# Hybrid attention and recurrence layer on eight cores: probabilities as the stationary operand, and gelu as one ScalarE function

## What was changed

The value product takes 128 probability columns as the stationary operand and 65 columns of values (64 and one of ones) as the moving one, so the output has queries on the partitions; up to eight matmuls replace two. The result is divided there by a 128 x 4 reciprocal and transposed on TensorE, four transposes per pair of heads, and ScalarE copies it to OT. The values are stored with 65 columns instead of 128 and once per block instead of four times. Gelu is ScalarE's own function, in the feed-forward part over groups of 4, 4, 4, 4, 3 and 3 channel pairs, whose first halves are all computed ahead of the second halves, and in the recurrent gate over two channels' tiles. There are six buffers for first halves instead of two, the product moves from GpSimd to VectorE, and the scheduler's table of durations has a lower floor for a matmul (0.035 for 0.06) and knows the four tables. The sample rows' gelu stays as it was. VTAP = False leaves the first taps on ScalarE.

```diff
+NACA = 6
+VTAP = False
+GROUPS = [range(0, 4), range(4, 8), range(8, 12), range(12, 16), range(16, 19), range(19, 22)]
+UPL = [(j, s) for g in GROUPS for s in range(2) for j in g]
...
+SETS = {AF.Exp: (0,), AF.Tanh: (0, 3), AF.Sqrt: (1,), AF.Ln: (2,), AF.Gelu_apprx_tanh: (3,)}
...
-        return self.op(max(0.06, nfree(rhs) / 2400.0 + 0.003), 0.17)
+        return self.op(max(0.035, nfree(rhs) / 2400.0 + 0.003), 0.17)
...
-    vs_s = dscr("vs_s", [NH, 128, NTILE, 128])
+    vs_s = dscr("vs_s", [NH, 128, NTILE, 65])
...
     # recurrent gate
-                        q.e.activation(out=GS[n % 2][:], in_=PS[banks.of("rg", n)], func=AF.Square
+                    for n in (m - 1, m):
+                        q.e.activation(out=GS[n % 2][:], in_=PS[banks.of("rg", n)], func=AF.Gelu_apprx_tanh
...
     # end of a head, VectorE
-                    q.e.reciprocal(out=DEN[:], in_=DEN[:]).then_inc(*A_dve.mark("rc", k, h))
+                q.e.reciprocal(out=d[:], in_=d[:]).then_inc(*A_dve.mark("rc", k, h))
...
+                q.e.tensor_tensor(out=ON[h // 2 % 2][:, :, h % 2 * 64:h % 2 * 64 + 64], in0=o[:, :, 0:64], in1=bcol(d[:], 64),
+                                  op=ALU.mult).then_inc(*A_dve.mark("on", k, h))
...
     # value products
-            q.e.matmul(PS[a][:, l0:512], VS[i % 3][:, tt, :], PT[m % 3][:, 0:n0], start=u == 0, stop=False)
-            q.e.matmul(PS[a][:, l1:512], VS[i % 3][:, tt + 1, :], PT[m % 3][:, n0:n0 + n1], start=False,
-                       stop=u == 4 * k + 3).then_inc(*A_av.mark("v", k, h, u))
+            for x, (off, lo) in enumerate(((0, l0), (n0, l1))):
+                for s in range(lo // 128, 4):
+                    o_ = off + s * 128 - lo
+                    i_ = q.e.matmul(PS[a][:, s * 65:s * 65 + 65], PT[m % 3][:, o_:o_ + 128], VS[i % 3][:, 2 * u % 8 + x, :],
+                                    start=(u, x, s) == (0, 0, 0), stop=(u - 4 * k - 2, x) == (s // 2, s % 2),
+                                    skip_group_check=True)
+                if x == 0:
+                    yield a_prio(k, h, u)
+            i_.then_inc(*A_av.mark("v", k, h, u))
...
+                for s in range(4):
+                    i = q.e.transpose(PSB[t][:, s * 128:(s + 1) * 128], ON[p % 2][:, s, :], IDB[:, :])
...
     # feed-forward gelu, ScalarE
-            q.e.activation(out=GF[j % 2][:], in_=ACA[j % 2][:], func=AF.Square).then_inc(*G_act.mark("sq", k, j))
...
-            q.e.activation(out=GF[j % 2][:], in_=GF[j % 2][:], func=AF.Tanh,
-                           scale=GC1 * GC2).then_inc(*G_act.mark("th", k, j))
+            for g in GROUPS:
+                for j in g:
+                    q.wait_ge(*T_dve.at("c3" if k == NOWN - 1 else "c2", k, j, 0))
+                for j in g:
+                    a = ac_of(k, j, 0)
+                    q.e.activation(out=a[:], in_=a[:], func=AF.Gelu_apprx_tanh).then_inc(*G_act.mark("g", k, j))
...
-            q.e.tensor_tensor(out=ACB[j % 2][:], in0=ACB[j % 2][:], in1=ACA[j % 2][:],
-                              op=ALU.mult).then_inc(*G_pool.mark("ab", k, j))
...
-            q.e.scalar_tensor_tensor(out=HT[:, j, :], in0=GF[j % 2][:], scalar=1.0, in1=ACB[j % 2][:], op0=ALU.add,
-                                     op1=ALU.mult).then_inc(*G_dve.mark("h", k, j))
+                q.e.tensor_tensor(out=HT[:, j, :], in0=ac_of(k, j, 0)[:], in1=ac_of(k, j, 1)[:],
+                                  op=ALU.mult).then_inc(*G_dve.mark("h", k, j))
```

More of the change, by code:

```diff
@@ L28 @@
 ND = 80
+NACA = 6
+VTAP = False
+GROUPS = [range(0, 4), range(4, 8), range(8, 12), range(12, 16), range(16, 19), range(19, 22)]
+UPL = [(j, s) for g in GROUPS for s in range(2) for j in g]
+UPOS = {x: i for i, x in enumerate(UPL)}
 GC1 = 0.044715
@@ L102, in wait_ge, with __init__ @@
             self.e.wait_ge(sem, value)
+SETS = {AF.Exp: (0,), AF.Tanh: (0, 3), AF.Sqrt: (1,), AF.Ln: (2,), AF.Gelu_apprx_tanh: (3,)}
 class Timed:
-    __slots__ = ("occ", "lat", "size", "incs")
-    def __init__(self, occ, lat, size):
-        self.occ, self.lat, self.size, self.incs = occ, lat, size, []
+    __slots__ = ("occ", "lat", "size", "table", "incs")
+    def __init__(self, occ, lat, size, table=None):
+        self.occ, self.lat, self.size, self.table, self.incs = occ, lat, size, table, []
     def then_inc(self, sig, key):
@@ L132, in wait_ge, with op @@
         self.items.append((sig, key))
-    def op(self, occ, lat=0.06, size=0):
-        o = Timed(occ, lat, size)
+    def op(self, occ, lat=0.06, size=0, table=None):
+        o = Timed(occ, lat, size, table)
         self.items.append(o)
@@ L147, in activation @@
         d = 0.095 + nfree(in_) / 1200.0 + 0.093 * ptr + (0.19 if accum_out is not None else 0.0)
[L148 to L152, removed]
+        return self.op(d, 0.09, table=SETS.get(func))
     def copy(self, out, in_):
@@ L221, in plan @@
     owner = {}
+    table = 0
     def fetch(th):
@@ L290, in plan @@
                 continue
+            if it.table and table not in it.table:
+                table = it.table[0]
+                t += 1.4
             t += it.occ
@@ L406, in build_program @@
     KP = [sb("KP%d" % i, [128, 512], BF16) for i in range(2)]
-    VX = [sb("VX%d" % i, [128, 8, 128], BF16) for i in range(2)]
+    VX = sb("VX", [128, 8, 4, 65], BF16)
     PTH = sb("PTH", [128, 512], BF16)
@@ L425, in build_program @@
     KX = [sb("KX%d" % i, [128, 1024], BF16) for i in range(3)]
-    VS = [sb("VS%d" % i, [128, 8, 128], BF16) for i in range(3)]
-    OSB = sb("OSB", [128, 512], F32)
-    DEN = sb("DEN", [128, 512], F32)
+    VS = [sb("VS%d" % i, [128, 8, 65], BF16) for i in range(3)]
+    ON = [sb("ON%d" % i, [128, 4, 128], BF16) for i in range(2)]
+    DEN = [sb("DEN%d" % i, [128, 4], F32) for i in range(2)]
     OT = sb("OT", [128, 4, 512], BF16)
-    ACA = [sb("ACA%d" % i, [128, 512], F32) for i in range(2)]
+    ACA = [sb("ACA%d" % i, [128, 512], F32) for i in range(NACA)]
     ACB = [sb("ACB%d" % i, [128, 512], F32) for i in range(2)]
-    GF = [sb("GF%d" % i, [128, 512], F32) for i in range(2)]
     HT = sb("HT", [128, NPAIR, 512], BF16)
@@ L478, in build_program @@
     R_act, R_pool, R_dve, R_pe = [sig("R_" + n) for n in ("act", "pool", "dve", "pe")]
[L479 removed]
+    A_qk, A_av, A_tr, A_act, A_dve = [sig("A_" + n) for n in ("qk", "av", "tr", "act", "dve")]
     F_pe, F_act, F_pool, F_dve = [sig("F_" + n) for n in ("pe", "act", "pool", "dve")]
[L481 removed]
+    T_act, T_dve, G_act, G_dve = [sig(n) for n in ("T_act", "T_dve", "G_act", "G_dve")]
     D_pe, D_act, D_pool, D_dve = [sig("D_" + n) for n in ("pe", "act", "pool", "dve")]
@@ L535, in C_gp @@
             q.e.tensor_copy(out=CKVB[:, j, 256:257], in_=FLAG)
[L536 to L539, removed]
+        q.e.memset(vx_ones(), 1.0).then_inc(*C_pool.mark("v1"))
         q.wait_ge(*C_pool.at("v1"))
[L541 to L544, removed]
+        q.e.tensor_scalar(out=vx_ones(), in0=vx_ones(), scalar1=FLAG, scalar2=1.0, op0=ALU.mult,
+                          op1=ALU.mult).then_inc(*C_pool.mark("v"))
         yield -8.0
@@ L580, in build_program @@
     CASTS = ([("o", n_, c_) for n_ in range(4) for c_ in range(2)] +
-             [("u", j_, s_) for j_ in range(NPAIR) for s_ in range(2)] +
+             [("u", j_, s_) for j_, s_ in UPL] +
              [("d", n_, c_) for n_ in range(4) for c_ in range(6)])
@@ L700, in K_sp @@
                 yield at_p(b, 0.55 + 0.03 * p)
[L701 to L708, removed]
+            if b == 1:
+                q.wait_ge(*K_pool.at("one"))
+            q.wait_ge(*K_act.at("vx", 4 * b + 3))
+            q.e.dma_start(out=vs_s[:, :, 4 * b:4 * b + 4, :].rearrange("h p s d -> p h (s d)"),
+                          in_=VX[:].rearrange("p h s d -> p h (s d)")).then_inc(*W_vs.mark(b))
+            yield at_p(b, 0.9)
         q.wait_ge(*K_pool.at("krb", NBLK - 1))
@@ L830, in K_gp @@
                 q.wait_ge(*K_pe.at("ho", 0))
-                q.wait_ge(*W_vs.at(2))
-                q.wait_ge(*W_vs.at(3))
+                q.wait_ge(*W_vs.at(0))
                 q.e.memset(CKVB[:, :, 256:257], 1.0)
-                for i in range(2):
-                    i_ = q.e.memset(vx_ones(i), 1.0)
-                i_.then_inc(*K_pool.mark("one"))
+                q.e.memset(vx_ones(), 1.0).then_inc(*K_pool.mark("one"))
                 yield at_p(0, 1.0)
@@ L1503, in R_mm @@
                     q.wait_ge(*L_wr.at(w))
-                    p = banks.take(q, ("rg", n), o, [(R_dve, ("g2", n))])
+                    p = banks.take(q, ("rg", n), o, [(R_act, ("gs", n))])
                     for k in range(8):
@@ L1514, in R_mm @@
             if c == 0:
-                p = banks.take(q, ("rg", 64), ONE, [(R_dve, ("g2", 64))])
+                p = banks.take(q, ("rg", 64), ONE, [(R_act, ("gs", 64))])
             else:
@@ L1582, in Ae_scalar @@
         for k in range(NOWN):
-            for h in range(8):
-                r = slice(64 * (h % 2), 64 * (h % 2) + 64)
-                if 8 * k + h >= 2:
```

(118 more changed lines are left out.)

165 lines of the change are left out of this document (53 added, 112 removed).

## The computation

```python
def mla_block(q_lat, q_rope, c_kv, k_rope, q_pos, k_pos):
    s = (einsum("bqhr,bkr->bhqk", q_lat, c_kv) + einsum("bqhe,bke->bhqk", q_rope, k_rope)) * SCALE
    s = where(k_pos // 64 <= q_pos // 64, s, NEG)
    p = softmax(s, axis=-1)
    return einsum("bhqk,bkr->bqhr", p, c_kv)

    # attention group: o_mla = o_lat @ w_uv, per head 64 wide
    # recurrent group
    h = linear_scan(a, u, h0)
    o_rg = h * jax.nn.gelu(rg_gate)                       # 512 channels
    x = x + concatenate([o_mla, o_rg], -1) @ w_out
    # gated feed-forward part, FF_DIM = 2816
    up = rmsnorm(x, norm_ffn_g) @ w_ffn_up
    upc = b_ffn_conv + sum over k of shifted(up, k) * w_ffn_conv[k]     # 3 taps
    x = x + (jax.nn.gelu(upc[..., :FF_DIM]) * upc[..., FF_DIM:]) @ w_ffn_down
```

## Baseline

| | us |
|---|---|
| median of 3 runs | 3088.19 (3084.06 to 3088.67) |
| span of the profiled execution, slowest core (its own time is not listed) | 3050.7 |
| spans of the 8 cores | 3035.4 to 3050.7 |
| TensorE matmuls busy | 2657.9 (87%) |
| ScalarE busy | 2164.7 (71%) |
| VectorE busy | 1983.1 (65%) |
| GpSimd busy | 723.5 (24%) |
| chain that ended last, by engine | PE 64%, ACT 10%, issue 8%, DMA 7%, DVE 6% |

### One profiled run, no edit

The page is one execution under the profiler, slowest core; times in us unless marked ns, Lnnn a source line. Parts: engine busy times, 40 slices in busy tenths (PEclk is TensorE's granted clock), DMA queues, the critical chain, the costliest instruction groups (busy, mean ns, idle before and its releaser), DMA issues.

```text
span 3050.7 us, 57652 instructions; the slowest of 8 cores (3035.4 to 3050.7 us)
## 1 busy us (share of the span) xinstructions
PE 2657.9 (87%) x15784; PEld 1439.4 (47%) x15784; DVE 1983.1 (65%) x3295; ACT 2164.7 (71%) x3204; POOL 723.5 (24%) x1368
## 2 busy tenths in 40 slices
PE   3454878999899999999999999999999699999896
PEld 1222433464355545654455444654446355546545
DVE  2564878967886787568754777446854335666585
ACT  2454667666876897689866998679996578886453
POOL 4313244322222122122301222012220112221232
PEclk8787989999999999999999999999999899999898
DMA  9758687567456655575457465574555666667753
GB/s 169 160 123 144 156 172 169 156 174 192 140 152 187 179 169 153 151 221 165 144 163 214 148 180 151 153 223 135 161 152 143 155 166 154 153 193 220 226 153 127
DMA packets 342990, 507.04 MB, mean 166 GB/s; under 512 B 114268, under 2 KB 144796, under 8 KB 341976
## 3 DMA queue, kind: packets, MB, share of 16 engines
q1 hardware_dynamic: 324680, 474.40, 55.2%
q0 software_dynamic: 18000, 28.94, 7.5%
HBM read 475.38 MB, written 78.25 MB: 181 GB/s over the span
## 4 chain that ended last, share of the span: by engine, by line
PE 64%; ACT 10%; issue 8%; DMA 7%; DVE 6%; POOL 3%; SPq 1%; ACTq 0%; DVEq 0%; POOLq 0%
PE PSA L1843 14%; PE PSA L1862 9%; PE PSA L1633 7%; PE PSA L1634 6%; PE PSA L1566 6%; PE PSA L1567 6%; ACT PT L1577 4%; PE PSA L1821 3%; PE PSA L1481 3%; DMA XT<-xp 2%; DMA kn_s<-KP 1%; POOL ACB L1938 1%; PE PSA L1201 1%; PE PSA L983 1%; PE PSA L1506 1%
## 5 line engine op out<-in xcount | busy, mean ns | idle before, releaser
L1577 ACT ACTIVATE PT<-PSA 128x1024 bf16<-128x1024 f32 (+2 forms) x1152 | 1107.8, 991 | 351.2 <-PE PSA L1567 319.2
L1843 PE MATMUL PSA<-XN2T,WF 128*128 128x512 bf16 x2816 | 679.7, 382 | 17.2 <-DVE ACA L1910 4.5
L1633 PE MATMUL PSA<-PT,VS 128*128 128x512 bf16 (+1 forms) x1152 | 433.8, 378 | 96.5 <-ACT PT L1577 76.1
L1566 PE MATMUL PSA<-QT,KX 128*128 128x512 bf16 (+1 forms) x1152 | 434.6, 378 | 64.7 <-ACT PT L1577 59.2
L1843 PEld LDWEIGHTS PSA<-XN2T,WF 128*128 128x128 bf16 x2816 | 272.2, 98 | 352.3 <-issue 48.6
L1938 POOL TENSOR_TENSOR ACB<-ACB,ACA 128x512 f32<-128x512 f32 x176 | 254.6, 1447 | 748.9 <-DVE ACB L1910 676.4
L1567 PE MATMUL PSA<-QT,KX 128*128 128x512 bf16 (+2 forms) x1152 | 428.7, 372 | 0.0
L1634 PE MATMUL PSA<-PT,VS 128*128 128x512 bf16 (+2 forms) x1152 | 427.5, 372 | 0.0
L1862 PE MATMUL PSA<-WF,HT 128*128 128x256 bf16 x2816 | 349.7, 274 | 8.9 <-DVE ACB L1905 6.0
L1862 PEld LDWEIGHTS PSA<-WF,HT 128*128 128x128 bf16 x2816 | 274.8, 98 | 86.0 <-issue 13.2
L1633 PEld LDWEIGHTS PSA<-PT,VS 128*128 128x128 bf16 x1152 | 113.2, 98 | 261.8 <-issue 189.9
(11 more groups left out here) (313 smaller groups left out, 4163.4 us busy)
## 6 DMA issues: line engine op xcount, KB each, us to landing
WF<-wup_s SPq DMA_DIRECT2D x352, 256.0 KB, 3.1
VS<-vs_s SPq DMA_DIRECT2D x288, 256.0 KB, 3.7
WF<-wdn_s SPq DMA_DIRECT2D x160, 256.0 KB, 3.4
KX<-kn_s SPq DMA_DIRECT2D x288, 128.0 KB, 3.2
KX<-kr_s SPq DMA_DIRECT2D x288, 128.0 KB, 3.5
XT<-xp SPq DMA_DIRECT2D x64, 512.0 KB, 6.1
WR<-wrgx_s SPq DMA_DIRECT2D x68, 256.0 KB, 4.9
vs_s<-VX SPq DMA_DIRECT2D x64, 256.0 KB, 3.5
```

Of the source, the lines that this page charges most:

```text
L1566: q.e.matmul(PSP[p][:, 0:n0], KX[i % 3][:, tt * 128:(tt + 1) * 128], QT[:, h, l0:512], start=True, stop=True)
L1577: q.e.activation(out=PT[m % 3][:, 0:n0 + n1], in_=PSP[banks.of("s", k, h, u)][:, 0:n0 + n1], func=AF.Exp, scale=SCALE).then_inc(*A_act.mar ...
L1633: q.e.matmul(PS[a][:, l0:512], VS[i % 3][:, tt, :], PT[m % 3][:, 0:n0], start=u == 0, stop=False)
L1843: i = q.e.matmul(PS[p], WF[w % 5][:, c * 128:(c + 1) * 128], XN2T[:, c, :], start=c == 0, stop=c == 7)
```

## A guess before measuring

The prediction took TensorE to bound the kernel where the change acts. TensorE saves about 197 us, of which 70% is counted: 3088 - 138 = 2950 us, range 2880 to 3040.

## Measured

The kernel now needs 4.6% less time.

| | before | after |
|---|---|---|
| median, us | 3088.43 (4 runs) | 2945.14 (4 runs) |
| ratio, with 95% interval | | 0.9538 (0.9472 to 0.9604) |
| profiled execution: its own time, us | not listed | 2933.36 |
| its span on the slowest core, us | 3050.7 | 2932.3 |
| spans of the 8 cores, us | 3035.4 to 3050.7 | 2902.4 to 2932.3 |

The changed kernel is 4.6% faster: 143 us by the medians, where 138 were forecast.

A forecast was written before the change was run, and what follows sets the result against it.

The forecast's parts named there:

- What bounds the middle: From 1500 to 1800 us TensorE bounds: its matmuls are busy 283.65 of 300 us, ScalarE 240.44.
- The price of a small matmul: In the value products, weight loads hide: 8,832 matmuls streaming 65 columns at 30 ns are 265 us of TensorE.
- The way to the other side: Weight-load bursts slow to 60 ns per matmul, TensorE gains 60 us, table loads stop exps: about 3150 us; slower, chance 0.10.
- The products of before: Old value products on TensorE: 2,208 blocks of 512 probability columns, a few narrower, 0.21 us each, about 470 us.
- ScalarE's balance: Squares or Tanhs (112 us), about 20 in gates, 18 of copies go; 128 table loads (164 us) come; stays near 2,180 us.
- The share of ScalarE in the middle: ScalarE, at 80% before the change, climbs to about 86%.
- The share that shows: Of the 197 us that come off TensorE, 70% is counted in the kernel's time: 138 us.
- the three probability buffers: Between ScalarE's exps and TensorE, three buffers barely cover the exps that table loads delay; no size of its own.
- VectorE and GpSimd: VectorE loses a multiply per pair and the wide reciprocals, GpSimd its products; neither bounds the middle.

## Looking back

### Why the prediction was right

The main cause is shown: the value products now stream 65 columns instead of 128 for every 128 probability columns of a key tile, which takes about 190 us off TensorE, the engine that bounds the middle of the kernel. With the products widened to 128 moving columns and the same other work, in an order that the scheduler laid out anew, the kernel took 1.011 of the time of before instead of 0.954. With the attention half of the change alone and gelu left as it was, it took 0.9543, the same as the whole change at 0.9538 within their intervals.

Point by point:

- What bounds the middle. The prediction said TensorE, with ScalarE at 80%. That holds: with 63 columns put back into each of the 8,832 products, 232 us at 2.4 GHz, the kernel was 177 us slower.
- The price of a small matmul. It said 30 ns with the weight load hidden, read from bursts of 8 and 24 matmuls in the trace of before. The changed kernel holds 31 ns at the full clock over its 8,832: 274 us instead of about 470. The way to the other side, 60 ns each, did not come. The products of before were misread as 2,208 with a few narrower ones; the trace has 2,304, whose columns make 2,208 full widths, so the 470 us stand.
- ScalarE's balance. It said Squares, Tanhs and copies go (150 us), 128 table loads come (164 us), and ScalarE stays near 2,180 us. Measured: 2171.8 us, with 113 more loads of 1283 ns than before (145 us), so the passes that went were worth 138: both terms were some 10% too large, and their errors cancel. The share of ScalarE in the middle was put at 86% and is 87% (260.23 of 300 us from 1500 to 1800 us), but it is as high, 261.81 us, in the kernel with old gelu, and 235.99 us with gelu's loads and 128 moving columns, so it is the shorter TensorE work and not the table loads that fills ScalarE there.
- The share that shows. It counted 70% of 197 us. This was a judgement from ScalarE's load, not a sum, so that 138 us lie this near to 143 is in part luck. Measured: 143 us of about 188 (470 less 274, and less some 8 for the transposes), 76%, and the widened products gave 76 to 83%. The prediction let the table loads explain a part of what does not show. But even with gelu left as it was, 0.0457 of the time came off, 141 us, so about a quarter of TensorE's saving is lost without any gelu load. The waits name a part of it: the value products waited 76 us for exps before and 87 us in that kernel (112 us in the changed one). And the gelu half gives and takes: with Tanh in gelu's place, the same order and otherwise the same instructions but 113 table loads less, the kernel took 0.9331 of the time of before, so the loads cost 64 us (give or take 23). The rest of the gelu half (fewer passes on ScalarE and VectorE, GpSimd's product gone, six buffers) gave about as much (0.9543 to 0.9331 is 65 us); which of these did it was not isolated. Nor was it tested whether the three probability buffers, which the prediction held to be scarce, set that share.
- Not foreseen: the granted clock. It went from 0.956 to 0.961 on the eight cores to 0.938 to 0.951. From 2100 to 2400 us it read 0.98 before and 0.93 after, where matmuls were busy 280 us before and 261 after: it fell where TensorE sat idle more. Not all of it is the change's doing: cores 0 to 3 also stood at a granted clock of 0.81 for 139 to 174 us of this execution, cores 4 to 7 (0.945 to 0.951) never. The kernel with old gelu has no such stretch. Its cores stood at 1.2 GHz for 303 to 344 us, those of before for 236 to 268. On the mean that is 62 us more at half rate, which by this estimate costs up to 31 us, a large part of the quarter that does not show. No run isolated it.
- VectorE and GpSimd. It said that neither bounds the middle. The kernel with old gelu has 170 us more on VectorE and 264 us more on GpSimd and runs in the same time; as table loads differ there too, this bounds their effect only together with the loads'.

How a table load costs time is seen on ScalarE of the changed kernel (start and length in us):

```profile
1751.07 1.02 ACT L1539 ACTIVATE PT<-PSA 128x1024 bf16<-128x1024 f32 x1 [0.51 <-PE PSA L1529]
1752.12 1.28 ACT L1926 ACT_TABLE_LOAD   x1
1753.41 2.19 ACT L1926 ACTIVATE ACA<-ACA 128x512 f32<-128x512 f32 x4
1755.62 1.28 ACT L1539 ACT_TABLE_LOAD   x1
1756.91 1.02 ACT L1539 ACTIVATE PT<-PSA 128x1024 bf16<-128x1024 f32 x1
```

and on TensorE at the same moment:

```profile
1752.35 0.41 PE L1596 MATMUL PSA<-VS,PT 128*128 128x65 bf16 x8
1752.60 0.38 PE L1528 MATMUL PSA<-QT,KX 128*128 128x512 bf16 x1
1752.82 0.38 PE L1529 MATMUL PSA<-QT,KX 128*128 128x512 bf16 x1
1753.03 3.62 PE L1820 MATMUL PSA<-XN2T,WF 128*128 128x512 bf16 x16
1758.08 0.40 PE L1596 MATMUL PSA<-VS,PT 128*128 128x65 bf16 x8 [1.43 <-ACT PT L1539]
```

The exp before the group ends at 1752.09 us and the next one starts at 1756.91: 4.8 us without one, of which 2.56 are the two table loads. TensorE first lives on what is at hand, a batch of value products, a pair of score matmuls and sixteen up projections. At 1756.65 it has run out and waits 1.43 us for the exp. Read so, a load costs a part of its length and not all because the order puts other matmuls under it, but not always enough; this is one group of 48, and the share itself is known only from the timed runs. The loads follow the gelus and precede the exps with no gap of their own (1755.60 to 1755.62, and 1756.90 to 1756.91). The Trainium skill ("ScalarE: Activation LUTs", section "What ACT_TABLE_LOAD costs") gives 1283 ns for a load, which this trace repeats to the nanosecond, and about 1380 ns of drain on top. No such drain shows in these rows, where a way in and back takes 2.6 us of ScalarE, and the measurement decides.

### What to carry to other kernels

Where a product can be laid out both ways, count the columns that stream: values 64 wide used as the moving operand cost 65 columns instead of 128, provided the trace shows that small matmuls with a weight load each run at the pace of their columns. Look for such a burst anywhere in the profile before designing around it. A ScalarE function from another table removes passes but stops everything else on that engine for the way in and back, so group its calls: here smaller groups with 65 loads more cost about 60 us, and with 113 loads fewer the kernel was about 64 us faster. Do not count a saving on the bounding engine in full: here about three quarters of it showed, with the next engine at 80 to 87% in the middle of the kernel and the granted clock a little lower. That share is one kernel's, not a rule.

### What the runs showed of the hardware

- Weight loads of 128 columns show 99 ns each, yet with 65 columns moving a pair of load and matmul takes 31 ns from start to start, and 55 ns with 128 columns moving. So the loads overlap one another and the matmuls, in thousands and not only in short bursts.
- The granted clock of TensorE was lower in the kernels with the 65-column products than in the kernel before on the same chip: 0.945 on the mean against 0.956 with old gelu, 0.949 and 0.944 against 0.955 with Tanh in the changed kernel's order and with smaller groups. With 128 columns moving and gelu as in the change it was 0.953 against 0.956. So less work on TensorE went with a lower clock, which gives back a part of the saving.
